# A product-key expert stage with later side work, four buffers for two late halves and gathers asked for in turn

### What is the reference?

```python
def peer_ffn(x, w_pq, sub_keys, u_tab, v_tab):
    ...
    def one(xb):
        q = (xb @ w_pq).reshape(PEER_BLOCK, PEER_HEADS, 2, PEER_QDIM // 2)
        s = jnp.einsum('phcd,hckd->phck', q, sub_keys).astype(jnp.float32)
        ts, ti = lax.top_k(s, PEER_TOPK)
        cand = ts[:, :, 0, :, None] + ts[:, :, 1, None, :]
        ...
        u = u_tab[eidx]
        v = v_tab[eidx]
        a = jax.nn.gelu(jnp.einsum('pd,phkd->phk', xb, u).astype(jnp.float32), approximate=False)
        return jnp.einsum('phk,phkd->pd', (g * a).astype(v.dtype), v)
```

### Which lines change?

Three things change. Pieces and pieces of retrieval start six to eight steps later, and the later part of their schedule is moved by two to six steps and is denser in places. The v gathers of halves 132 and 133 go to the u parts of the buffers, which wait for dots instead of for multiplications; halves 134 and 135 then wait for the multiplication of four halves earlier. In each step GpSimd asks for two u gathers, two v gathers, two u gathers, two v gathers.

```diff
--- before.py
+++ after.py
@@ -594,17 +594,31 @@
         def buf(h, r):
             return 4 * (h % 2) + r
 
+        V_IN_U = (N_HALL - 4, N_HALL - 3)
+
+        def v_part(g, k):
+
+            z = 0 if g in V_IN_U else D
+            return uv[buf(g, k)][:, z:z + D]
+
+        def v_loaded(g, k):
+
+            if g in V_IN_U:
+                return s_ur[buf(g, k)], 16 * (N_HALL // 2 + 1)
+            return s_vr[buf(g, k)], 16 * (g // 2 + (1 if g < N_HALL - 2 else 0))
+
         PER_R, PER_RS = 16, 7
-        AFTER = list(range(K0))
-        AFTER += [50 + 5 * st // 2 + (0, 0, 1)[k] for st in range(DB) for k in range(3)]
-        AFTER += [70 + 2 * st + (0, 0, 1)[k] for st in range(DB) for k in range(3)]
-        AFTER += [86]
-        AFTER += [87 + k for k in (0, 0, 1, 2, 3, 4, 5, 5, 6, 7, 8, 9, 10, 11, 11, 12, 13, 14, 15, 16, 16, 17, 18, 19, 20, 21, 21, 22)]
-        AFTER += [109 + k for k in (0, 2, 2, 3, 4, 5, 6, 7, 8, 8)]
-        R_AFTER = [1 + 5 * k // 3 for k in range(PER_R)]
-        R_AFTER += [43, 44, 45, 46, 47, 48, 49, 49, 50, 50, 51, 52, 53, 54, 55, 56]
-        R_AFTER += [57 + k for k in range(PER_R)]
-        R_AFTER += [118, 118, 119, 119, 120, 120, 121]
+        U_ALONE = 6
+        AFTER = [U_ALONE + k for k in range(K0)]
+        AFTER += [56 + 2 * st + (0, 0, 1)[k] for st in range(DB) for k in range(3)]
+        AFTER += [72 + 2 * st + (0, 0, 1)[k] for st in range(DB) for k in range(3)]
+        AFTER += [88]
+        AFTER += [89 + k for k in (0, 0, 1, 2, 3, 4, 5, 5, 6, 7, 8, 9, 10, 11, 11, 12, 13, 14, 15, 16, 16, 17, 18, 19, 20, 21, 21, 22)]
+        AFTER += [111 + k for k in (0, 2, 2, 3, 4, 5, 6, 7, 8, 8)]
+        R_AFTER = [U_ALONE + 2 + 4 * k // 3 for k in range(PER_R)]
+        R_AFTER += [49, 50, 51, 52, 53, 54, 54, 55, 55, 56, 56, 57, 58, 59, 60, 61]
+        R_AFTER += [62, 62, 63, 64, 65, 65, 66, 67, 68, 69, 70, 70, 71, 72, 73, 73]
+        R_AFTER += [120, 120, 121, 121, 122, 122, 123]
         assert len(AFTER) == N_PIECES and AFTER == sorted(AFTER) and AFTER[-1] < N_HP - 1
         assert len(R_AFTER) == (PT - 1) * PER_R + PER_RS and R_AFTER == sorted(R_AFTER)
         assert all(R_AFTER[PER_R * t - 1] < H0[t] - 1 for t in range(1, PT)) and R_AFTER[-1] < N_HP - 1
@@ -785,25 +799,31 @@
 
             half_rows = i["uv"].rearrange("e (z d) -> (e z) d", z=2)
 
-            def load_u(h):
+            def load_u(h, rs=range(4)):
                 t, s0 = half_slots(h)
-                if h >= 2:
+                if h >= 2 and not rs[0]:
                     pool.wait_ge(s_dot, h - 1)
-                for r in range(4):
+                for r in rs:
                     nc.gpsimd.indirect_dma_start(uv[buf(h, r)][:, 0:D], None, half_rows,
                                                  bass.IndirectOffsetOnAxis(eidx_u[:, t % 2, s0 + r:s0 + r + 1], 0))\
                         .then_inc(s_ur[buf(h, r)], 16)
 
-            def load_v(g):
+            def load_v(g, ks=range(4)):
 
                 t = half_slots(g)[0]
-                if g >= 2:
+                if ks[0]:
+                    pass
+                elif g in V_IN_U:
+                    pool.wait_ge(s_dot, g + 3)
+                elif g > V_IN_U[1]:
+                    pool.wait_ge(s_free, g - 3)
+                elif g >= 2:
                     pool.wait_ge(s_free, g - 1)
-                for k in range(4):
+                for k in ks:
                     c = 32 * ((g - H0[t]) // 8) + 8 * k + g % 8
-                    nc.gpsimd.indirect_dma_start(uv[buf(g, k)][:, D:2 * D], None, half_rows,
+                    nc.gpsimd.indirect_dma_start(v_part(g, k), None, half_rows,
                                                  bass.IndirectOffsetOnAxis(vidx_u[:, t % 3, c:c + 1], 0),
-                                                 element_offset=D).then_inc(s_vr[buf(g, k)], 16)
+                                                 element_offset=D).then_inc(v_loaded(g, k)[0], 16)
 
             pool.wait_ge(s_cpv, 2)
             for z in range(2):
@@ -817,9 +837,13 @@
                 if h + 1 < N_HALL:
                     if h + 1 in H0:
                         pool.wait_ge(s_idx, H0.index(h + 1) + 1)
-                    load_u(h + 1)
+                    load_u(h + 1, range(0, 2))
                 if h >= LAG_V:
-                    load_v(h - LAG_V)
+                    load_v(h - LAG_V, range(0, 2))
+                if h + 1 < N_HALL:
+                    load_u(h + 1, range(2, 4))
+                if h >= LAG_V:
+                    load_v(h - LAG_V, range(2, 4))
                 if h == 8 * (N_Q - 1) + 3:
 
                     pool.wait_ge(s_free, 8 * (N_Q - 2))
@@ -1335,12 +1359,12 @@
                     for c2 in range(2):
                         mm(PB[c2][:, :], alpha_p, x_sb[:, t, c2 * 512:c2 * 512 + 512], True, False)
                 for k in range(4):
-                    pe_eng.wait_ge(s_vr[buf(g, k)], 16 * (g // 2 + 1))
+                    pe_eng.wait_ge(*v_loaded(g, k))
                 for c2 in range(2):
                     for k in range(4):
                         c = 32 * (8 * k + j)
                         last = mm(PB[c2][q32[k], :], spread_w[n % 2][:, c:c + 32],
-                                  uv[buf(g, k)][:, D + c2 * 512:D + c2 * 512 + 512],
+                                  v_part(g, k)[:, c2 * 512:c2 * 512 + 512],
                                   g == H0[PT], g + 1 in H0 or g + 1 == N_HALL)
                 last.then_inc(s_free, 1)
```

### What did one profiled run look like?

The page is one execution under the profiler, slowest core; times in us unless marked ns, Lnnn a source line. Parts: engine busy times, 40 slices in busy tenths (PEclk is TensorE's granted clock), DMA queues, the critical chain, the costliest instruction groups (busy, mean ns, idle before and its releaser), DMA issues.

```text
span 2187.2 us, 21054 instructions
## 1 busy us (share of the span) xinstructions
PE 1511.0 (69%) x7484; PEld 878.8 (40%) x7484; DVE 1228.7 (56%) x2892; ACT 348.8 (16%) x751; POOL 1180.3 (54%) x1132
## 2 busy tenths in 40 slices
PE   7999988994756437487488776996676744733343
PEld 6544656692423112165355555764233321110000
DVE  3532772298978745545786677343444553475431
ACT  1221333121212100011011111110312400000000
POOL 0000000004677777776677776777577674677763
PEclk9999966995558668598798988998787977866656
DMA  4212772336899999999999998999999999999996
GB/s 142 78 55 84 46 273 88 127 116 232 293 406 371 356 373 409 403 397 404 399 374 380 410 412 318 399 411 409 356 409 410 411 412 408 403 393 399 409 355 236
DMA packets 203975, 698.18 MB, mean 319 GB/s; under 512 B 38176, under 2 KB 52192, under 8 KB 195360
## 3 DMA queue, kind: packets, MB, share of 16 engines
q0 software_dynamic: 161504, 604.58, 71.1%
q1 hardware_dynamic: 42368, 92.27, 12.9%
HBM read 690.38 MB, written 10.55 MB: 320 GB/s over the span
## 4 chain that ended last, share of the span: by engine, by line
POOL 33%; PE 26%; DMA 17%; issue 11%; DVE 10%; ACT 1%; SPq 1%; POOLq 0%; DVEq 0%; ACTq 0%
POOL arena L804 17%; PE bank L834 16%; POOL arena L793 15%; DMA arena<-in_uv,arena 11%; PE bank L2169 8%; DMA arena<-in_w_pq 3%; PE bank L846 2%; DVE arena L2077 2%; DVE arena L1812 1%; DMA arena<-in_kslc,arena 1%; DVE arena L1809 1%; POOL arena L772 1%; DMA arena<-in_kwin 1%; SPq L2144 1%; ACT arena L1364 1%
## 5 line engine op out<-in xcount | busy, mean ns | idle before, releaser
L834 PE MATMUL bank<-arena 128*32 128x512 f32 (+11 forms) x5682 | 1115.4, 540 | 475.2 <-DMA arena<-in_uv,arena 410.1
L2077 DVE CUSTOM_DVE_ANT_0 arena<-arena 128x1024 f32<-128x1024 f32 x544 | 657.5, 1225 | 596.9 <-DMA arena<-in_uv,arena 586.3
L834 PEld LDWEIGHTS bank<-arena 128*32 128x32 f32 (+3 forms) x5682 | 619.4, 168 | 925.3 <-issue 776.5
L804 POOL DMA_INDIRECT arena<-in_uv,arena x544 | 576.0, 1059 | 290.5 <-issue 166.8
L793 POOL DMA_INDIRECT arena<-in_uv,arena x544 | 563.3, 1035 | 305.2 <-issue 162.0
L2169 PE MATMUL bank<-arena 128*128 128x272 f32 (+7 forms) x960 | 256.2, 456 | 21.1 <-DMA arena<-in_xT 8.0
L846 PE MATMUL bank<-arena 128*128 128x128 f32 (+2 forms) x736 | 141.0, 337 | 158.3 <-ACT arena L1508 63.0
L2169 PEld LDWEIGHTS bank<-arena 128*128 128x128 f32 (+2 forms) x960 | 151.7, 185 | 121.9 <-issue 87.9
L846 PEld LDWEIGHTS bank<-arena 128*128 128x128 f32 (+2 forms) x736 | 100.0, 173 | 224.8 <-ACT arena L1508 71.5
L758 POOL DMA_DIRECT2D arena<-out_p_kc x2 | 1.4, 688 | 320.8 <-DMA out_s_C<-arena 320.8
L1364 ACT ACTIVATE arena<-bank 128x512 f32<-128x512 f32 (+6 forms) x230 | 113.8, 521 | 351.2 <-PE bank L846 251.5
(11 more groups left out here) (251 smaller groups left out, 711.5 us busy)
## 6 DMA issues: line engine op xcount, KB each, us to landing
arena<-in_w_pq SPq DMA_DIRECT2D x10, 2048.0 KB, 9.6
arena<-in_uv,arena POOLq DMA_INDIRECT x1088, 10.1
arena<-in_w_out SPq DMA_DIRECT2D x6, 2048.0 KB, 11.5
arena<-in_w_in SPq DMA_DIRECT2D x5, 2048.0 KB, 8.1
arena<-in_w SPq DMA_DIRECT2D x4, 2048.0 KB, 12.8
arena<-in_w_pq SPq DMA_DIRECT2D x8, 1024.0 KB, 18.5
arena<-in_subk SPq DMA_DIRECT2D x3, 1024.0 KB, 7.8
arena<-in_xT SPq DMA_DIRECT2D x2, 1088.0 KB, 7.7
```

The lines of the kernel that those rows point to most:

```text
L804: nc.gpsimd.indirect_dma_start(uv[buf(g, k)][:, D:2 * D], None, half_rows, bass.IndirectOffsetOnAxis(vidx_u[:, t % 3, c:c + 1], 0), elemen ...
L834: return te.matmul(out, l, r, start=start, stop=stop)
L2077: last = ve.tensor_tensor_reduce(out=uv[b][:, 0:D], in0=uv[b][:, 0:D], in1=x_sb[:, t, :], scale=1.0, scalar=0.0, op0=ALU.mult, op1=ALU.add ...
```

### What were the times without the change?

| | before |
|---|---|
| median of 3 runs | 2193.57 us (2189.99 to 2197.04) |
| profiled execution | 2189.04 us, span 2187.2 us |
| TensorE busy | 1511.0 us (69%) |
| VectorE busy | 1228.7 us (56%) |
| ScalarE busy | 348.8 us (16%) |
| GpSimd busy | 1180.3 us (54%) |
| software DMA queue (gathers) | 604.58 MB, 71.1% of 16 engines' span |
| DMA, mean over the span | 319 GB/s |
| u gathers | 544, 1035 ns each on GpSimd |
| v gathers | 544, 1059 ns each on GpSimd |

### What did the forecast say?

The prediction took the DMA engines as the loop's bound, with gains only where they starve. From 2193.6 us it took 20 at the start and 9 at the end, added 7 for deferred work: 2171 us, range 2150 to 2190.

### Did it help?

New time over old: 1.015, so slower.

The changed kernel took 2225.90 us (2219.82 to 2227.97), beside 2191.78 us for the kernel before: a ratio of 1.015, 95% interval 1.0119 to 1.0182. It is 34.1 us slower.

The account below looks back on a forecast made before the run.

Parts of the forecast that it names:

- Asking in turn takes 2.5 us of slack from each ring, which the steady steps have.: In each step's gather order: alternating u and v moves no byte and takes about 2.5 us of slack per ring.
- The DMA engines are the bound: In the loop body: DMA moves 407 GB/s, so a gather costs 1.29 us and a step with eight 10.3 us.
- All eight early halves keep near 6 us: a gain of about 20 us.: At the loop's start: without pieces in the first six steps, eight halves take 48 us instead of 67.7.
- Some 9 us: At the end, v gathered alone: one GpSimd wait for TensorE disappears (5.3 us), the next becomes short (about 4).
- may cost 7 us: In steps with v gathers: deferred VectorE work, five more retrieval pieces and a denser third retrieval may cost 7 us.
- The sum: Whole kernel: 2193.6 less 20 at the start, less 9 at the end, plus 7 for deferred work, gives 2171 us.
- The way to slower that I named: In turn, last gathers land later, so longer pieces stop GpSimd sooner: 0.3 us for 127 steps, 2209 us; slower 0.08.

### Why was the prediction wrong?

**The main cause.** Asking for gathers in turn (two u, two v, two u, two v in a step) instead of in blocks (four u, then four v) made the kernel slower. That order alone, put into the kernel before, took 2238.8 us against 2188.9; the changed kernel with the order put back took 2169.5 us against 2225.9. It costs 50 to 56 us and buries the 20 us that the other two parts win. Most of that passes through three engines. In turn, the last u gather of a half is asked for two places later and the first v gather of a step two places earlier, so between them lie 12 gathers instead of 16. In that stretch VectorE must finish the dots and its piece, ScalarE its exponential, TensorE its piece, and only then TensorE does the multiplication that frees the v buffers. One such chain in the changed kernel, from its timeline (start, length, engine, line and operation, [idle before, released by]):

```profile
562.91 0.94 POOL L807 DMA_INDIRECT arena<-in_uv,arena  x1 [0.30 <-issue]
...
569.42 1.23 DVE L2101 CUSTOM_DVE_ANT_0 arena<-arena 128x1024 f32<-128x1024 f32 x1 [0.70 <-DMA arena<-in_uv,arena]
...
570.58 0.48 DVE L1833 MAX8 arena<-arena 128x8 f32<-128x128 f32 x2
...
574.38 0.15 DVE L1939 TENSOR_SCALAR arena<-arena 128x1 f32<-128x1 f32 x1
574.56 0.58 ACT L1532 ACTIVATE arena<-bank,arena 128x384 f32<-128x384 f32 x1 [7.65 <-DVE arena L1939]
...
575.29 0.91 PE L870 MATMUL bank<-arena 128*128 128x128 f32 x3 [3.65 <-ACT arena L1532]
...
577.23 9.74 PE L858 MATMUL bank<-arena 64*128 64x384 f32 x36
...
579.25 0.94 POOL L807 DMA_INDIRECT arena<-in_uv,arena  x1 [0.30 <-issue]
...
585.80 0.94 POOL L824 DMA_INDIRECT arena<-in_uv,arena  x1 [5.61 <-PE bank L858]
```

The last u gather of half 9 is issued at 562.91 us and its dot starts at 569.42. VectorE's retrieval and piece follow (MAX8 to TENSOR_SCALAR), ScalarE starts the exponential at 574.56, TensorE the piece at 575.29; the rest of the piece and the multiplication lie in the run that begins at 577.23. GpSimd has issued its twelfth gather after the one at 562.91 at 579.25, and the next one, a v gather, gets out only at 585.80, after 5.61 us in which it asked for nothing. With the multiplication moved ahead of the pieces on TensorE, which takes the pieces of that step out of this chain, the order in turn took 2193.7 us and blocks took 2180.5: 13 us apart instead of 50. Swapped blocks (v first, 8 gathers between) fell from 2304.2 to 2186.8 us by that one edit, which gives it back 16 gathers, and the kernel before with its 16 took 2186.0 beside it.

**"Asking in turn takes 2.5 us of slack from each ring, which the steady steps have."** This was the step that failed, a term put at 0 that measured 50 to 56. I looked at each ring by itself and at steps without pieces. There it is true: from half 127 to half 132 both kernels need 10.2 us a step and wait for nothing at a u gather (2013.1 to 2064.2 us before, 2051.7 to 2102.9 after). But the loss does not arise there, and the ring's own lead is not what counts most: with the two blocks of a step swapped both rings keep their slack, and the kernel took 114.8 us more. What counts is the path from u through the pieces to v. Six orders with 16, 12, 10, 10, 10 and 8 gathers on it cost 0, 50, 77, 88, 90 and 115 us, 12 to 15 us for each gather below 16. Above 16 little is left to win: 24 gathers instead of 16, by the edit on TensorE under blocks, gave 5.5 us.

**"The DMA engines are the bound" (407 GB/s, 1.29 us a gather).** Right in the stretches that it was read from, incomplete over the loop. From half 127 to half 132 a gather takes 1.28 us, and 40 of them in 51 us are the 409 GB/s that the DMA moves there. But GpSimd has no more room than the DMA. From the page of the kernel before:

```profile
L804 POOL DMA_INDIRECT arena<-in_uv,arena x544 | 576.0, 1059 | 290.5 <-issue 166.8
L793 POOL DMA_INDIRECT arena<-in_uv,arena x544 | 563.3, 1035 | 305.2 <-issue 162.0
```

A gather holds GpSimd for 0.94 us at its shortest and then leaves a gap of 0.30, 1.24 us together; at the mean length of 1.05 us it is 1.35 us. So of the 1667 us from the first to the last issue GpSimd spends 1468 us on the 1,088 gathers and their gaps, where the DMA at 1.29 us each needs 1404, and waits for TensorE and VectorE fill 154.6 us more. (The 1468 hold one stop of 12.3 us before a v gather, for which the trace names no engine.) Those waits come out in the time for the most part. For the two engines the changed kernel waited 199.5 us, the one with the order alone 210.5, and the one with swapped blocks 303.6. The last is 149 us more than before; its gather instructions and gaps took 35 us less, which leaves 114, and the kernel was 115 us slower.

**"All eight early halves keep near 6 us: a gain of about 20 us."** The mechanism is right: from 540 to 560 us the DMA rose from 261 to 355 GB/s. The size was off, by a miscount: the first gathers of halves 4 and 9 were read as four halves apart, but they are five, so 67.7 us stood for nine steps, which at 6 us need 54. The gain was to be about 14 us; the trace shows 12.5 us (55.2 instead of 67.7).

**"Some 9 us" at the end**, where v is gathered alone. Right in size. The last gathers went from 38.7 us late to 29.6 us late, 9.1 us won; with the order in blocks the corresponding gain was 8 us. The waits went otherwise than I said (one gone, the next one short): those at halves 132, 134 and 135 (5.30, 4.10 and 1.31 us) are all gone, that at half 130 fell from 4.09 to 3.19, and a new one of 2.20 us came at half 131.

**The denser schedule "may cost 7 us".** It cost less. With the order in blocks the changed kernel was 12.0 us ahead at half 8 and still 10.0 us ahead at half 127.

**The sum.** Without the order the prediction of 2171 us would have been right: that kernel took 2169.5 us, 19.5 us less than the kernel before, where 22.6 were forecast. That is partly luck, since two errors nearly cancelled in it: the gain at the start was put about 8 us too high, the cost of the schedule in the middle about 5 us too high. The way to slower that I named was the right one in outline (later landings stop GpSimd sooner, 38 us, 2209 us), and I gave it 8%. It deserved far more: the trace of before already showed 103.9 us of waits for TensorE at 30 v gathers before half 128, so many steps with pieces had no slack to give away.

**What stays open.** With the multiplication ahead of the pieces, turns still cost 13 us more than blocks, though 20 gathers lie on the path, more than in the kernel before. GpSimd's own gather instructions took 1158 us there and 1149 with blocks, which may be part of it; this was not separated. The shorter lead inside each ring (11 instead of 13 gathers from the last one of a half to the first that reuses its buffer) may be the rest. Nor was it tried why, with the same 10 gathers on the path, one order costs 77 us and two cost 88 and 90. In the one at 77 (two u, four v, two u) the waits of u gathers for dots grew by 55 us and those of v gathers by 36, so there the u ring itself bears part of the loss: the count on one path does not tell it all.

### What carries over to other kernels?

Before reordering requests in a queue that serves several consumers, follow each wait of the queue back through every engine's program order to the request that it finally depends on, and count the requests between the two; do that across streams, not only within one. When the issuing engine is no faster on average than the DMA, a stop cannot be made up for later, so the steps with other work decide, not the steady ones. And try placing the work that frees buffers ahead of side work on its engine: here that alone took 37 of 50 us off the cost of one order and 109 of 115 off that of another.

### What did the runs show that was not expected?

Some gathers held GpSimd for 1.98 us instead of 0.94. In the changed kernel one of them fell on three dots in a row on VectorE:

```profile
558.19 1.22 DVE L2101 CUSTOM_DVE_ANT_0 arena<-arena 128x1024 f32<-128x1024 f32 x1
...
559.34 1.22 DVE L2101 CUSTOM_DVE_ANT_0 arena<-arena 128x1024 f32<-128x1024 f32 x1
559.38 1.98 POOL L824 DMA_INDIRECT arena<-in_uv,arena  x1 [0.30 <-issue]
...
560.49 1.22 DVE L2101 CUSTOM_DVE_ANT_0 arena<-arena 128x1024 f32<-128x1024 f32 x1
...
561.67 0.94 POOL L807 DMA_INDIRECT arena<-in_uv,arena  x1 [0.30 <-issue]
```

The gather that starts at 559.38 us ends at 561.36, 0.35 us before the dot that began at 560.49. It isn't alone: in the kernel before 215 of the 1,088 gathers held GpSimd for over 1.0 us, and for 74% of their time a dot was running on VectorE, against 25% for the others. The Trainium skill, page "SBUF — State Buffer", section "SBUF: two separate sides", says that VectorE and GpSimd lock a port pair of SBUF against each other for a whole instruction, where the VectorE operation is in a two-port mode, or has two inputs in SBUF and the GpSimd operation reads SBUF; and that an operation of the first kind keeps GpSimd from writing DMA descriptors. The dots have two inputs in SBUF, and the rows agree in direction; which of these cases they are, if any, no run here separated.

From half 127 to half 132 of the kernel before, 51 us in which the loop moves little but gathers of 4 KB rows from HBM, the DMA ran at 409 GB/s. The Trainium skill, page "DMA: Bandwidth & Descriptors", section "Where 436 GB/s comes from", puts the HBM limit of one core at about 358 GB/s, half of what a stack gives two cores, and says that it binds for loads from HBM. The measurement, with one core at work, is higher, and it decides.

The order in which the same 1,088 gathers were asked for, in a loop that has the same work on every engine, moved the time by up to 5.3%.
